# The output-gate columns of the first mixer multiplied earlier, and a norm weight folded into the gate's weights, in a hybrid decoder layer

### What does this kernel compute?

```python
h = rms_norm(x, g_mix)
qa, ka, va, ra, ga_low, qb, kb, vb = split(h @ w_in)          # ra: the GLA output gate, 512 columns
log_a = log_sigmoid(ga_low @ w_gla_gate_up + b_gla_gate) / 16
oa = gla_chunked(qa, ka, va, log_a)
oa = rms_norm(oa, g_gla_out) * silu(ra)
ob = dilated_mixture(partial_rope(qb), partial_rope(kb), vb)
x = x + concat(oa, ob) @ w_out
q = rms_norm(x, g_peer) @ w_peer_q                            # 8 heads x 2 halves x 128
# top 16 of the sums of the two halves' scores against 128 keys each -> 16 experts a head
x = x + sum over 128 (head, k) of  gelu(h_peer . u[e]) * softmax_gate * v[e]
gate = sigmoid(rms_norm(x, g_ple) @ w_ple_gate)
x = x + (p @ w_ple_proj) * gate
out = rms_norm(x, g_final)
```

### What does the change do?

The two chunks of the output gate (`C_R`, `C_R + 1`) are multiplied as units 8 and 9 and no longer as the last two; the places of the later chunks and the times of their loads and splits move accordingly. Their splits now stand on ScalarE right behind the copy of unit 1, and on VectorE ahead of the masking of the GLA scores. The gate's silu and its product with `g_gla` come before the end of the units. The first GLA output is made in unit 25 (before: both in unit 24) and the second after the first quarter of the output projection. The second query chunk (`C_WQ + 1`) is split in the expert stage. The norm weight `g_ple` is no longer multiplied into the tail's activations: it comes as 128 x 8 values in place of a 512 KB broadcast, and is multiplied into the four gate chunks when they are split, in eight instructions each in place of one.

```diff
     low, high = [("L", i) for i in range(W_RING)], [("H", i) for i in range(W_RING)]
     places = {n: ring(n) for n in range(C_R + 1)}
-    places[C_R + 1] = t[0], t[1]
-    places.update({C_OUT + i: at for i, at in enumerate(((t[2], t[3]), (t[4], ("M", 1)), (("M", 0), ("M", 2)), (t[5], low[1])))})
-
-    raw = (low[2], high[2], low[0], high[0], own_span, t[0], t[2], t[3])
-    rounded = (high[1], t[1])
+    places[C_R + 1] = t[4], t[5]
+    places.update({C_GV + i: at for i, at in enumerate(((low[2], high[2]), (low[0], high[0])))})
+    places.update({C_OUT + i: at for i, at in enumerate(((low[1], ("M", 0)), (high[1], t[5]), (t[0], ("M", 1)), (t[2], ("M", 2))))})
+
+    raw = (t[4], t[1], t[3], low[2], high[2], low[0], high[0], low[1])
+    rounded = (own_span, high[1])
     places.update({C_WQ + h: (raw[h], rounded[h % 2]) for h in range(PH)})
-    places[C_PLE] = t[4], low[0]
-    gate = ((t[5], high[0]), (low[1], own_span), (low[2], t[0]), (high[2], high[1]))
+    places[C_PLE] = t[0], t[3]
+    gate = ((t[2], low[2]), (t[5], high[2]), (t[4], low[0]), (t[1], own_span))
     places.update({C_GATE + i: at for i, at in enumerate(gate)})
     return places
 
...
-        if before:
+        before = [m for m in range(n) if place in self.places[m] and m != C_R + 1]
+        if n == C_R + 1:
+            eng.wait_ge(*self.first_left)
+        elif before:
             eng.wait_ge(*self.used[before[-1]])
         elif place in self.left:
             eng.wait_ge(*self.left[place])
...
+    def scaled_hi(self, act, n, scale):
+
+        self.wait_landed(act, n)
+        self.wait_free(act, n, self.places[n][1])
+        for k in range(KD):
+            last = self.nc.scalar.activation(self.row(n, 0, k), self.raw(n)[:, 2 * k:2 * k + 2, :], ACT.Copy, scale=scale[:, k:k + 1])
+        last.then_inc(self.hi_done, 1)
+
+    def scaled_lo(self, dve, n, scale):
+        dve.wait_ge(self.hi_done, n)
+        for k in range(KD):
+            last = self.nc.vector.scalar_tensor_tensor(out=self.row(n, 1, k), in0=self.raw(n)[:, 2 * k:2 * k + 2, :],
+                                                       scalar=scale[:, k:k + 1], in1=self.row(n, 0, k).bitcast(F32),
+                                                       op0=ALU.mult, op1=ALU.subtract)
+        last.then_inc(self.lo_done, 1)
...
-        units = [(C_VB + c, t) for ts in ((0, 1), range(2, KT_TILES)) for c in range(2) for t in ts]
+        units = [(C_VB + c, t) for ts in ((0, 1), (2, 3)) for c in range(2) for t in ts]
+        units += [(C_R, OWN), (C_R + 1, OWN)] + [(C_VB + c, t) for c in range(2) for t in (OWN, OTHER)]
         KX = len(units)
         units += [("kx", k) for k in range(KD)]
-        units += [(C_GV + c, t) for c in range(2) for t in (OWN, OTHER)] + [(C_R, OWN), (C_R + 1, OWN)]
+        units += [(C_GV + c, t) for c in range(2) for t in (OWN, OTHER)]
...
-            for t in PREFIX[KT_TILES - 2:]:
-                load_x_before(t, m["first_done"], NT)
+            W.load(sp, C_R + 1)
             W.load(sp, 4)
             W.load(sp, C_GQ)
             swap_keys(0)
             W.load(sp, C_VB)
             W.load(sp, C_VB + 1)
             swap_keys(1)
+            W.load(sp, C_R)
...
             for t in (0, 1):
                 load_x_before(t, m["unit_done"], units.index((C_VB + 1, 1)) + 1)
-            W.load(sp, C_GV + 1)
             for t in (2, 3):
                 load_x_before(t, m["unit_done"], units.index((C_VB + 1, 3)) + 1)
-            for n in (*range(C_R, C_OUT + 4), *range(C_WQ, C_WQ + 5)):
+            W.load(sp, C_GV)
+            for t in (6, 7):
+                load_x_before(t, m["unit_done"], units.index((C_R + 1, OWN)) + 1)
+            W.load(sp, C_GV + 1)
+            for n in range(C_OUT, C_WQ + 5):
                 W.load(sp, n)
 
             sp.wait_ge(*W.left["T", OWN])
             sp.dma_start(keys, a["keysT"]).then_inc(s["keys_in"], 16)
-            for n in range(C_WQ + 5, C_GATE + 2):
+            for n in (*range(C_WQ + 5, C_PLE), C_GATE + 1, C_PLE, C_GATE):
                 W.load(sp, n)
 
...
@@ -663,41 +688,39 @@
                 if 0 <= i < AP_ and place == 1:
                     normal(2 * i + 1)
                 if u == ATT + 2 * AH:
-                    W.hi(act, C_OUT + 1)
                     W.hi(act, C_OUT + 2)
-                    square_heads()
+                    W.hi(act, C_OUT + 3)
                 if units[u][0] == "kx":
                     kx_part(u - KX)
                 else:
                     copy_unit(u)
+                if u == 1:
+                    W.hi(act, C_R)
+                    W.hi(act, C_R + 1)
+                if u == U - 1:
+                    square_heads(0)
                 gate_decays(u)
-                if u in (2, 3):
-                    x_before_hi(X_ORDER[u - 2])
                 if u == 5:
                     keys_hi()
+                if u in (6, 7):
+                    x_before_hi(X_ORDER[u - 6])
+                if u in (8, 9):
+                    x_before_hi(X_ORDER[u - 6])
+                if u == 10:
                     W.hi(act, C_GV)
-                if u in (6, 7):
-                    x_before_hi(X_ORDER[u - 4])
-                if u == 8:
+                if u in (11, 12):
+                    x_before_hi(X_ORDER[u - 7])
+                if u == 13:
                     W.hi(act, C_GV + 1)
-                if u in (10, 11):
-                    x_before_hi(X_ORDER[u - 6])
-                if u == KX + 2:
-                    W.hi(act, C_R)
                 if u == KX + KD:
-                    W.hi(act, C_R + 1)
+                    A(opened, opened, ACT.Silu).then_inc(m["opened"], 1)
+                    W.hi(act, C_OUT)
                 if u == KX + KD + 1:
-                    W.hi(act, C_OUT)
-                if u == KX + KD + 3:
-
-                    A(o_t[:, 0:1], gT[:, 0:1], ACT.Silu)
-
-            act.wait_ge(m["unit_copied"], plain[-1])
-            A(opened, opened, ACT.Silu).then_inc(m["opened"], 1)
-            W.hi(act, C_OUT + 3)
+                    W.hi(act, C_OUT + 1)
+
+            square_heads(1)
             W.hi(act, C_WQ)
             opened_hi()
-            W.hi(act, C_WQ + 1)
             for c in range(NC_):
                 act.wait_ge(m["x_turned"], c + 1)
                 A(hT[0][:, 2 * c:2 * c + 2, :], columns(x_turned(ps, c)), ACT.Copy).then_inc(m["hT_hi"], 1)
...
 
+            W.lo(dve, C_R)
+            W.lo(dve, C_R + 1)
             dve.wait_ge(m["intra_done"], GP)
             dve.wait_ge(m["attn_zero"], 1)
             dve.wait_ge(m["const_in"], CONSTS)
@@ -840,7 +865,6 @@
                 for h in range(GH):
                     V.copy_predicated(attn[0:w, h, :, cols], mask[0:w, :, cols].bitcast(U32), scores[0:w, h % 2, h // 2, :, cols])\
                         .then_inc(m["attn_ready"], 1)
-            W.lo(dve, C_GV)
             dve.wait_ge(m["tables_in"], 32)
...
-                if u == ATT + 2:
+                if u == ATT + 3:
+                    W.lo(dve, C_GV)
+                if u == KX:
                     W.lo(dve, C_GV + 1)
-                if u == KX + 3:
-                    W.lo(dve, C_R)
                 if u == KX + KD + 1:
                     copy_state()
-                if u == KX + KD + 2:
-                    W.lo(dve, C_R + 1)
-                if u == KX + KD + 3:
                     W.lo(dve, C_OUT)
+                    dve.wait_ge(m["opened"], 1)
+                    TT(opened, opened, g_gla, ALU.mult).then_inc(m["opened"], 1)
                 if u == ATT + 2 * AH:
-                    W.lo(dve, C_OUT + 1)
-                    W.lo(dve, C_OUT + 2)
+                    for c in range(1, 4):
+                        W.lo(dve, C_OUT + c)
             heads_roots()
-            dve.wait_ge(m["opened"], 1)
-            steps(TT(opened, opened, g_gla, ALU.mult))
+            dve.wait_ge(m["opened"], 2)
             open_heads()
-            W.lo(dve, C_OUT + 3)
             opened_lo()
             W.lo(dve, C_WQ)
             dve.wait_ge(m["peer_in"], 16)
@@ -952,8 +973,6 @@
                 cols = slice(c * CW, (c + 1) * CW)
                 steps(TT(x1[:, cols], x1[:, cols], ps[:, OUT_BANKS[c], 0:CW], ALU.add))
                 TT(xg[:, cols], x1[:, cols], g_peer[:, cols], ALU.mult).then_inc(m["x_scaled"], 1)
-                if c == 1:
-                    W.lo(dve, C_WQ + 1)
                 if c >= 2:
                     lo_of_hT(c - 2)
             lo_of_hT(NC_ - 2)
...
                     pe.wait_ge(m["state_ready"], GH)
+                else:
+
+                    pe.wait_ge(m["o_summed"], 2)
+                pe.wait_ge(m["unit_copied"], plain[units.index((C_GV + c, OTHER))])
                 for j in range(2):
                     h, rows = 2 * c + j, slice(j * GDK, (j + 1) * GDK)
                     out = ps[:, 4 + j, c * GDV:(c + 1) * GDV]
@@ -1230,9 +1252,8 @@
                         turn(2 * i + place - 2)
                 if 0 < i <= AP_ and place == 0:
```

(85 more changed lines are left out.)

1 line of the change is left out of this document (removed).

### Where does the old version spend its time?

How to read it: one execution, slowest core, us unless ns; L and a number is a source line. 1 busy time by engine, 2 the same in 40 slices (tenths; PEclk the granted TensorE clock), 3 DMA queues, 4 the chain that set the end, 5 groups by cost and what they waited for, 6 DMA issues and landing times.

```text
span 660.9 us, 7089 instructions; the slowest of 8 cores (652.7 to 660.9 us)
## 1 busy us (share of the span) xinstructions
PE 521.0 (79%) x2422; PEld 338.4 (51%) x2422; DVE 402.4 (61%) x892; ACT 297.4 (45%) x638; POOL 204.9 (31%) x165
## 2 busy tenths in 40 slices
PE   8998999999999438768867767777777765875885
PEld 5987899999998314324324324323323332432354
DVE  3647668655478656558557557558558568555555
ACT  4452736654545323444443444443543544535423
POOL 0009522320000323234334234334334343353610
PEclk9999999999999767997998997987998989978779
DMA  8996044135387999999999999999999999999930
GB/s 215 266 341 220 13 165 166 67 128 191 129 319 260 315 333 316 347 344 326 336 330 340 338 343 340 324 340 339 318 347 342 340 340 333 344 338 340 329 139 32
DMA packets 37093, 182.28 MB, mean 276 GB/s; under 512 B 3889, under 2 KB 12482, under 8 KB 17218
## 3 DMA queue, kind: packets, MB, share of 16 engines
q0 software_dynamic: 18752, 134.23, 59.6%
q1 hardware_dynamic: 18306, 47.61, 21.7%
HBM read 180.91 MB, written 0.52 MB: 275 GB/s over the span
## 4 chain that ended last, share of the span: by engine, by line
PE 38%; DMA 33%; DVE 16%; ACT 6%; SPq 4%; issue 2%; POOL 0%; DVEq 0%; ACTq 0%; POOLq 0%
DMA x_rows<-in_experts,x_expert 31%; PE ps L1716 14%; PE ps L974 8%; DVE x_rows L1616 5%; PE ps L983 3%; PE ps L1180 3%; DMA x<-in_x_own 3%; PE ps L1780 2%; SPq L410 2%; DVE big L194 2%; PE ps L1690 1%; DVE w_L L194 1%; PE ps L1267 1%; ACT x_diag L1440 1%; ACT x_weight L1434 1%
## 5 line engine op out<-in xcount | busy, mean ns | idle before, releaser
L1716 PE MATMUL ps<-x_rows,x_diag 128*128 128x512 f32 x508 | 270.5, 666 | 105.2 <-ACT x_diag L1440 104.9
L1616 DVE CUSTOM_DVE_ANT_0 x_rows<-x_rows,xg 128x1024 f32<-128x1024 f32 x128 | 155.9, 1223 | 136.6 <-DMA x_rows<-in_experts,x_expert 135.3
L1396 POOL DMA_INDIRECT x_rows<-in_experts,x_expert x126 | 149.9, 1190 | 253.1 <-PE ps L1716 240.7
L1716 PEld LDWEIGHTS ps<-x_rows,x_diag 128*128 128x128 f32 x508 | 97.6, 210 | 232.3 <-ACT x_diag L1440 151.0
L1431 ACT ACTIVATE x_acts<-x_dots,s_norm 128x1 f32<-128x1 f32 x128 | 37.7, 294 | 216.7 <-DVE x_dots L1616 215.7
L974 PE MATMUL ps<-w_H,big 128*128 128x256 f32 x320 | 60.9, 286 | 0.8 <-ACT m_late_raw L583 0.8
L1440 ACT ACTIVATE x_diag<-s_ident,x_weight 128x128 f32<-128x128 f32 x127 | 51.0, 401 | 4.1
L974 PEld LDWEIGHTS ps<-w_H,big 128*128 128x128 f32 x320 | 50.8, 191 | 1.7 <-ACT m_late_raw L583 1.0
L974 PE MATMUL ps<-w_L,big 128*128 128x256 f32 x160 | 45.3, 283 | 0.0
L1434 ACT ACTIVATE x_weight<-x_gate,x_acts 128x1 f32<-128x1 f32 x128 | 37.7, 295 | 4.2
L194 DVE TENSOR_TENSOR w_L<-w_L_raw,w_H 128x2048 fp32r<-128x2048 f32 x12 | 28.7, 2393 | 10.4 <-ACT w_H L190 10.4
(11 more groups left out here) (323 smaller groups left out, 809.6 us busy)
## 6 DMA issues: line engine op xcount, KB each, us to landing
w_L_raw<-in_w_chunks SPq DMA_DIRECT2D x14, 1024.0 KB, 6.7
big_raw<-in_w_chunks SPq DMA_DIRECT2D x9, 1024.0 KB, 9.7
big_raw<-in_xT SPq DMA_DIRECT2D x8, 512.0 KB, 8.7
big_raw<-in_x_before SPq DMA_DIRECT2D x6, 512.0 KB, 7.6
w_H_raw<-in_w_chunks SPq DMA_DIRECT2D x3, 1024.0 KB, 9.2
x_rows<-in_experts,x_expert POOLq DMA_INDIRECT x126, 13.2
m_late_raw<-in_x_before SPq DMA_DIRECT2D x3, 512.0 KB, 11.6
hT_raw<-in_x_before SPq DMA_DIRECT2D x2, 512.0 KB, 14.0
```

Source lines behind the costliest of these rows:

```text
L1396: nc.gpsimd.indirect_dma_start(rows[i % RING][:], None, a["experts"], bass.IndirectOffsetOnAxis(ap=expert[:, i:i + 1], axis=0))\
L1616: V.tensor_tensor_reduce(out=u, in0=u, in1=xg[:], scale=1.0, scalar=0.0, op0=ALU.mult, op1=ALU.add, accum_out=dots[:, i:i + 1]).then_inc(m ...
L1716: return mm(ps[:, 4 + half, :], diag[i % DIAG][:], rows[i % RING][:, halves[half]], start=(i == 0), stop=(i == LAST - 1), skip_group_check ...
```

### How long did it take before?

| | before |
|---|---|
| median of 3 runs | 660.99 us (659.06 to 662.47) |
| the profiled execution | 663.13 us |
| its span on the slowest core, core 0 | 660.9 us (others 652.7 to 659.9) |
| mean granted TensorE clock, core 0 | 0.930 |
| busy on core 0 | PE 521.0, DVE 402.4, ACT 297.4, POOL 204.9 us |
| chain that ended last, by engine | PE 38%, DMA 33%, DVE 16%, ACT 6% |

### What did the forecast say?

TensorE sets the pace up to 212 us, then the gathers at about 340 GB/s with DMA engines full. Waits +4.2, tail -0.7, broadcast -1.5, seam -0.5 and splits +0.5 sum to +2.0 us: 662.4 us, range 658 to 666.5.

### What happened to the run time?

The kernel now needs 1.2% more time.

| | before | after |
|---|---|---|
| median | 660.3 us (659.06 to 662.47, 4 runs) | 669.41 us (668.33 to 670.3, 4 runs) |
| ratio to before | | 1.012 (95% interval 1.0092 to 1.0149) |
| span of the profiled execution, slowest core | 660.9 us | 667.6 us |
| mean of the eight cores' spans | 657.1 us | 662.8 us |

What follows compares the result with a forecast made beforehand.

Steps and rivals of the forecast that it cites:

- the two waits: TensorE before the expert stage: waits from the early splits on ScalarE and early remainders on VectorE, together +4.2 us.
- TensorE's clock behind a wait: TensorE's product units before the expert stage: no term given; delays were priced only as waiting time, +4.2 us.
- the seam: TensorE between last unit and expert stage: old waits of 0.66 and about 0.4 us; put at 0, gaps at best -0.5 us.
- the ring of gather buffers: Expert stage: eight-piece splits cost ScalarE and VectorE about 1 us each a chunk; all but the last hidden, +0.5 us.
- ScalarE's two splits and the table load: ScalarE ahead of the decays: 5 us in all, so decays and the waiting TensorE come about 2.3 us later.
- the two remainders on VectorE: VectorE ahead of the masking: 4.5 us against 2.6 us of slack before the first scores, 1.9 us more.
- the tail gives 0.7 us back: Tail's last chain: the product with the norm weight is gone, -0.7 us.
- 0.5 MB less of DMA: DMA-bound stretch of the gathers: the norm weight's broadcast is gone, -1.5 us at 340 GB/s.

### Why was the prediction right in its direction of cost and wrong in its size?

**The main cause.** The two chunks of the output gate were split on ScalarE right behind the copy of the second product unit's result and on VectorE right ahead of the masking of the GLA scores, both on paths that TensorE waits for. With those four instructions put behind the work that TensorE waits for, and nothing else changed, the ratio to the kernel before fell from 1.012 to 1.0048, and the stretch from the decays to the first expert query from 115.0 to 109.7 us (mean of the cores; 108.7 before). Two copies of the same length whose results nobody uses, put into the kernel before at ScalarE's place, cost 0.7% by themselves. The prediction forecast 662.4 us, within 658 to 666.5; the kernel took 669.4. It had the two waits right, and what it had wrong are three other terms: TensorE's clock behind a wait, which it put at nothing, the time of the seam between the two stages, and the ring of gather buffers.

**That ScalarE's two splits and the table load delay the decays by about 2.3 us, and TensorE with them: right.** TensorE's wait ahead of the fifth unit, for ScalarE's copy of the third unit's result, went from 0.8 to 3.1 us on all eight cores.

**That the two remainders on VectorE cost 1.9 us more: right.** TensorE's new wait before the first scores of the window attention is 1.8 us on all cores, and it vanished when the remainders were put behind the mask.

**That idle time is all that a delay costs TensorE: wrong, this is the first step that failed.** The sum had 4.2 us for the two waits and nothing for the clock. The profile shows 4.1 us of waits and then, on five of eight cores, a granted clock of 0.50 in the unit behind the first wait: on core 0 its 24 products took 5.49 us in place of about 3.1, which is 1.2 in place of 2.4 GHz. This accounts for the three values of the stretch from the decays to the first query: 113.8 us is 108.7 plus the waits (2.3 + 1.8) and the seam (1.0); 115.3 and 116.4 us add 1.5 and 2.6 us of clock. The mean over the cores is 1.2 us, but the time is that of the slowest core, and core 0 lost 2.6. With the first wait filled by 24 products whose results nobody used, the clock stayed at 1.00 there on all cores, in the one profile that was taken. The Trainium skill, page "TensorE: Matmul & The Clock Gate", Part 1, says that a hardware activity monitor halves the array's clock after idle time and that its window runs freely, so that the moment of a change varies. The trace agrees with the halving (0.50 behind a 3.1 us wait on five cores); that three cores kept 1.00 behind the same wait fits a free-running window, but no run here shows the window itself.

**That the new order leaves the seam to the expert stage as it is, or wins 0.5 us: wrong, by 1.0 to 1.5 us.** With the four instructions late, the stretch up to the first query is still 1.0 us longer, on all eight cores to within 0.05 us. After the last unit TensorE waits 1.41 us once, for the remainder of the turned heads, where it waited 0.66 and 0.43 us. On core 0 idle time accounts for 0.5 us of the 1.0 (2.97 against 2.43 us in the stretch), and TensorE is 0.4 us longer busy (106.7 against 106.3 us, with as many products); what with was not followed.

**That the ring hides all but the last eight-piece split, +0.5 us: wrong, the second step that failed.** GpSimd gathers the expert rows into six buffers, and the prediction let this ring cover three of the four splits of the tail's gate weights. Its price of about 1 us more on each engine was nearly right: a folded split takes 3.3 us on ScalarE and then 3.3 us on VectorE, against 1.89 and 2.29, so that 1.4 and 1.0 us are added and the row's dot product behind it comes 2.4 us later. But the ring did not cover it: behind three of the four splits GpSimd waited 7.9 to 9.7 us on core 0 for a free buffer, against 5.2 to 5.5, and the DMA engines ran dry; on core 0 they were busy for 0.74 of the time from 590 to 600 us. Why the wait grew by up to 4.5 us where the dot product came 2.4 us later was not followed. With the fold alone the kernel's ratio was 1.0017 (0.9996 to 1.0037), no gain, though the tail was won. The Trainium skill, page "VectorE: DVE Perf Modes", section "The TRN2 errata", says that VectorE and ScalarE pay a fixed extra cost for each instruction that reads SBUF, so that small operands suffer most; the trace agrees: eight pieces of 128x256 took 1.75 times as long as one of 128x2048 on ScalarE, and 1.4 times on VectorE, though the pieces also multiply by the norm weight, and no run shows what that adds.

**That the tail gives 0.7 us back: right in direction, too small.** It gave 1.9 us in the mean. The norm product of 0.69 us is gone from the chain. A part of the rest is clock: on core 0 the first 24 products of the tail's gate took 4.62 us at a mean granted clock of 0.63 in place of 5.49 us at 0.50. Before, the tail's length differed by core from 24.6 to 27.4 us, after from 23.8 to 25.3. With and without the four early instructions, the kernels with the fold had a tail of 23.9 to 24.3 us in the mean of the cores, those without it 25.5 to 26.2. The prediction had no such term, so the gain beyond 0.7 us was luck.

**That 0.5 MB less of DMA is worth 1.5 us: not seen.** From the first gather to the last add the kernel took 409.8 us against 409.1. That stretch holds the saving and the starved moments together, and no run took them apart. One trace of each is also thin for a difference of 0.7 us: in the kernels of one and the same chip whose expert stage is that of the change, the stretch took 409.6 to 410.5 us, and 408.5 us in the kernel before with the two extra copies.

In sum, in the mean of the cores: waits +4.1, clock +1.2, seam +1.0, expert stage +0.7, tail -1.9, and +0.6 in the first 104 us, where before and after differ by core both ways. That is +5.7 us, the difference of the mean spans. The prediction's sum was +2.0 us. Of the 3.7 us between, the expert stage makes 1.7 (+0.7 where it had -1.5 and +0.5), the seam 1.5 (+1.0 where it had -0.5), the clock 1.2 and the first 104 us 0.6, and the tail takes 1.2 back. The slowest core lost 6.7 us in the profiled executions, and 1.2% or 7.9 us by the ratio of all runs.

### What carries over to other kernels?

When work is moved to an earlier place, look first at what each helper engine has to do next there, and for whom: a split of 1.9 us that finds its data ready is still in the way if the following instruction feeds TensorE. Price a new wait of 2 to 3 us on TensorE as the wait plus up to the same again for the clock (here 0, 1.5 or 2.6 us by core behind 3.1 us), and take the worst core, since that is the one that is timed. Before a per-row factor is folded into weights by cutting one wide instruction into eight, compare the sum of both engines' pieces with the slack of the ring behind them: here blocks of 6.6 us took from the gathers about what the tail won.

### What did the runs show of the hardware that was not expected?

- A single wait can cost the clock or not, on cores that do the same thing: 3.1 us of idle time was followed by half the clock on five of eight cores, a wait of 3.3 us on seven of eight in the kernel before with two extra copies on ScalarE, and the later wait of 1.8 us on two of eight once the first was back at 0.8 us.
- The fall need not lie in the wait. With the two extra copies in the kernel before, TensorE of core 0 came back from 3.3 us of idle time with products of 0.28 us and fell to 0.41 us each 0.7 us later, while it was busy.
- With one wait filled with products, core 0 kept its clock there (1.00) and lost it behind the next wait (0.89 from 122 to 138 us), where the kernel after had 1.00. With the first wait gone and nothing filled in, two other cores lost it in that second place, so it is not shown that the filling moved the loss.
